# The opening of a two-model kernel taken tile by tile, the first modulation's shifts as one-column products on TensorE

**Trace summary.** One profiled execution on the slowest core, in us unless ns is written; L12 is line 12 of the kernel. 1 busy time (PEld: TensorE's weight loads), 2 busy tenths in 40 slices (PEclk: granted clock), 3 DMA queues, 4 the chain that ended last, 5 costly groups with the idle time before them and its releaser, 6 DMA issues.

```text
span 1925.7 us, 37216 instructions
## 1 busy us (share of the span) xinstructions
PE 1876.5 (97%) x15630; PEld 1795.4 (93%) x15630; DVE 1419.0 (74%) x2600; ACT 1047.9 (54%) x1665; POOL 23.1 (1%) x36
## 2 busy tenths in 40 slices
PE   6999999999999999999999999999999999999998
PEld 5999999999999999999999988889999988899998
DVE  7887686778768887777766568896766689867665
ACT  3664565454446745654544434765655456656554
POOL 0100000000002000000000000000000000000000
PEclk7999999999999999999999999999999999999999
DMA  8556645458654565546465534332655344325552
GB/s 324 197 197 239 219 165 209 175 219 299 256 212 145 192 233 206 207 163 215 183 239 193 206 140 176 110 114 87 235 193 194 131 155 149 113 88 197 197 192 93
DMA packets 52770, 358.98 MB, mean 186 GB/s; under 512 B 5995, under 2 KB 8651, under 8 KB 9980
## 3 DMA queue, kind: packets, MB, share of 16 engines
q1 hardware_dynamic: 52476, 356.54, 51.5%
q10 hardware_dynamic: 128, 0.07, 0.0%
HBM read 355.41 MB, written 1.08 MB: 185 GB/s over the span
## 4 chain that ended last, share of the span: by engine, by line
PE 85%; DVE 8%; ACT 4%; issue 1%; DMA 1%; SPq 0%; DVEq 0%; ACTq 0%
PE projected L488 40%; PE projected L1584 19%; PE mixed L488 8%; PE mixed L1584 6%; DVE cth L2055 1%; DVE cacc L2055 1%; DMA w_mod<-in_first_ada_dram 1%; PE projected L1638 1%; PE mixed L1804 1%; PE mixed L1737 1%; PE mixed L1710 1%; PE mixed L568 1%; PE mixed L581 1%; PE mixed L648 1%; PE mixed L1726 1%
## 5 line engine op out<-in xcount | busy, mean ns | idle before, releaser
L405 DVE TENSOR_TENSOR w_lo<-raw,w_hi 128x1024 fp32r<-128x1024 f32 x340 | 408.6, 1226 | 181.5 <-ACT w_hi L774 180.1
L774 ACT ACTIVATE w_hi<-raw 128x1024 fp32r<-128x1024 f32 x338 | 349.5, 1058 | 282.0 <-PE projected L488 221.2
L488 PE MATMUL projected<-u_hi,w_hi 128*128 128x256 f32 x1728 | 483.9, 280 | 2.7 <-DVE u_lo L993 2.7
L488 PE MATMUL projected<-u_lo,w_hi 128*128 128x256 f32 x1728 | 478.2, 277 | 0.0
L488 PE MATMUL projected<-u_hi,w_lo 128*128 128x256 f32 x1728 | 478.1, 277 | 0.0
L488 PEld LDWEIGHTS projected<-u_hi,w_hi 128*128 128x128 f32 x1728 | 324.7, 188 | 7.1 <-issue 6.2
L488 PEld LDWEIGHTS projected<-u_lo,w_hi 128*128 128x128 f32 x1728 | 324.9, 188 | 0.0
L488 PEld LDWEIGHTS projected<-u_hi,w_lo 128*128 128x128 f32 x1728 | 324.8, 188 | 0.0
L1526 DVE TENSOR_TENSOR w_lo<-raw,w_hi 128x1024 fp32r<-128x1024 f32 x200 | 241.2, 1224 | 100.2 <-ACT w_hi L1886 100.2
L1886 ACT ACTIVATE w_hi<-raw 128x1024 fp32r<-128x1024 f32 x200 | 207.6, 1059 | 116.4 <-PE projected L1584 99.3
L1584 PE MATMUL projected<-u_hi,w_hi 128*128 128x256 f32 x960 | 267.8, 279 | 3.2 <-DVE w_lo L1526 3.2
(11 more groups left out here) (409 smaller groups left out, 3845.4 us busy)
## 6 DMA issues: line engine op xcount, KB each, us to landing
raw<-in_stream_dram SPq DMA_DIRECT2D x324, 1024.0 KB, 4.9
w_mod<-in_first_ada_dram SPq DMA_DIRECT2D x8, 1024.0 KB, 14.9
band<-bias_rows SPq DMA_DIRECT2D x1, 3072.0 KB, 13.7
x<-in_xT_dram SPq DMA_DIRECT2D x1, 1024.0 KB, 4.8
out_dram<-uf SPq DMA_DIRECT2D x4, 256.0 KB, 2.5
tri<-in_tri_dram SPq DMA_DIRECT2D x2, 384.0 KB, 4.1
c<-in_c_dram SPq DMA_DIRECT2D x1, 512.0 KB, 6.5
mask<-in_mask_dram SPq DMA_DIRECT2D x1, 384.0 KB, 25.5
```

The costliest lines, as they stand in the source:

```text
L405: eng.tensor_tensor(part(w_lo, step, half), raw_half(step, half), part(w_hi, step, half).bitcast(F32), ALU.subtract).then_inc(s_lo_dve, 1)
L488: m = pe.matmul(out, a, b, start=start and n == 0, stop=stop and n == 2, **kw)
L774: act.activation(part(w_hi, step, half), raw_half(step, half), ACT.Copy).then_inc(s_hi, 1)
```

**Old kernel.**

| what | value |
|---|---|
| median of 3 runs | 1928.18 us (1928.1 to 1929.62) |
| the profiled execution | 1927.84 us, span 1925.7 us |
| TensorE busy over the span | 1876.5 us, 97% |
| VectorE, ScalarE busy | 1419.0 us (74%), 1047.9 us (54%) |
| ScalarE's rounding of a half chunk (w_hi<-raw), from 0 to 75 us | 1050 ns |
| one third step of u on VectorE (u_lo), one on ScalarE (u_hi) | 482 ns, 510 ns |
| LDWEIGHTS of 128 columns and of 16 in the first projections | 188 ns and 94 ns |
| last product that made the variance of x ends | 15.8 us |
| first chunk of v begins on TensorE (behind 4 idle turns) | 47.67 us |

**Task.**

```python
c_act = jax.nn.silu(c)                       # c: (1, 1024)
h = layer_norm(x)                            # x: (1, 256, 1024)
for l in range(DEPTH):
    ada = (c_act @ w_ada[l] + b_ada[l])[:, None, :]
    sh1, sc1, g1, sh2, sc2, g2 = jnp.split(ada, 6, axis=-1)
    u = h * (1.0 + sc1) + sh1
    y = mixer(u, w_in[l], ...)               # z = u @ w_in, then q, k, v, gates, attention
    ...
```

**Change tried.** The first modulation is laid out anew: chunk i holds the weights of shift tile i (as stationary operands) and of scale tile i (as rows for VectorE's dot). The shift of a tile is eight accumulated one-column fp32 products on TensorE, with a column of silu(c) that comes by a small transfer of its own. VectorE makes one dot a chunk in place of two. Each tile's fold, u, q/k products and gate products follow in a loop over the tiles; the gate products stood behind all of q/k's first chunk before. The first chunk of w_in is loaded ahead of all 8 modulation chunks, its split is made ahead, and the nine idle products ahead of q/k become two behind each of the first five tiles.

```diff
@@ -513,13 +513,14 @@
                     if KT - 1 in tiles:
                         m.then_inc(s_used, 1)
 
-        def project_first(step, x, ready, idle=0):
+        def project_first(step, x, ready):
             out = bank(step)
             split(step, 1)
-            keep_busy(pe, out, ident, idle)
             slot = MAIN1.index(step) % SPLIT
             hi, lo = (w[:, slot, :].rearrange("p (h k n) -> p h k n", h=2, k=KT) for w in (w_hi, w_lo))
             for kt in range(KT):
+                if ready == 0 and kt + 1 < KT:
+                    k["project_shift"](pe, kt + 1)
                 pe.wait_ge(s_u, ready + kt + 1)
                 for half in range(2):
                     m = product(out[:, half * T:(half + 1) * T], (hi[:, half, kt, :], lo[:, half, kt, :]),
@@ -527,6 +528,18 @@
                                 skip_group_check=True)
                     if kt == KT - 1:
                         m.then_inc(s_used, 1)
+                if ready == 0:
+                    if kt == 0:
+                        pe.wait_ge(s_gw_lo, 1)
+                    project_gate(kt)
+                    if kt < 5:
+                        keep_busy(pe, PB[3], ident, 2)
+
+        def project_gate(kt):
+            m = product(MB[0][0:4 * MH, 0:T], (wgate_hi[:, kt, :], wgate_lo[:, kt, :]),
+                        (u_hi[:, kt, :], u_lo[:, kt, :]), kt == 0, kt == KT - 1)
+            if kt == KT - 1:
+                m.then_inc(s_gt, 1)
 
         def project_tokens(step, x):
             out = bank(step)
@@ -597,14 +610,13 @@
         for step in PLAN1:
             kind, N, l, i = local(step)
             if kind == "gate":
-                pe.wait_ge(s_gw_lo, l + 1)
-                for kt in range(KT):
-                    m = product(MB[0][0:4 * MH, 0:T], (wgate_hi[:, kt, :], wgate_lo[:, kt, :]),
-                                (u_hi[:, kt, :], u_lo[:, kt, :]), kt == 0, kt == KT - 1)
-                m.then_inc(s_gt, 1)
+                if l:
+                    pe.wait_ge(s_gw_lo, l + 1)
+                    for kt in range(KT):
+                        project_gate(kt)
             elif kind == "qk":
                 if i == 0:
-                    project_first(step, (u_hi, u_lo), 16 * l, 0 if l else 9)
+                    project_first(step, (u_hi, u_lo), 16 * l)
                 else:
                     if i == 4:
                         pe.wait_ge(s_used, done(("v", 4 * l + 3)))
@@ -779,7 +791,7 @@
                 for n in due(MAIN1, step):
                     round_weights(n)
             if kind == "u":
-                for kt in range(KT):
+                for kt in range(KT) if N else ():
                     act.wait_ge(s_uf, 8 * N + kt + 1)
                     act.activation(u_hi[:, kt, :], sq[:, kt, :], ACT.Identity, bias=fold[:, 1, kt:kt + 1])\
                        .then_inc(s_uh, 1)
@@ -984,7 +996,7 @@
                     rest_weights(n)
             vec = vecs[:, l]
             if kind == "u":
-                for kt in range(KT + 1):
+                for kt in range(KT + 1) if N else ():
                     if kt < KT:
                         dve.scalar_tensor_tensor(out=sq[:, kt, :], in0=cen[:, kt, :], scalar=fold[:, 0, kt:kt + 1],
                                                  in1=rstd[:], op0=ALU.mult, op1=ALU.mult).then_inc(s_uf, 1)
@@ -2365,7 +2377,9 @@
...
-    dots = place("x_dots", [P, 2 * KT], 73)
+    dots = place("x_dots", [P, KT], 73)
+    c_col = place("c_col", [P, KT], 74)
+    cact_col = place("cact_col", [P, KT], 75)
     x = place("x", [P, KT, T], 84)
...
     s_dve, s_act = k["sems"]["s_dve"], k["sems"]["s_act"]
     s_w = [sem(f"x_weights_landed{i}") for i in range(KT)]
+    s_ccol, s_shift = sem("condition_column_ready"), sem("x_shifts_projected")
...
+    def project_shift(pe, i):
+        pe.wait_ge(s_w[i], 16)
+        for j in range(KT):
+            m = pe.matmul(k["MB"][1 + i % 2][:, i:i + 1], w[:, i, j * P:(j + 1) * P], cact_col[:, j:j + 1],
+                          start=j == 0, stop=j == KT - 1)
+        m.then_inc(s_shift, 1)
+
+    k["project_shift"] = project_shift
+
     def sync(sp):
         sp.dma_start(x[:], A["xT"]).then_inc(s_x, 16)
         sp.dma_start(c[:], A["c"].to_broadcast([P, D])).then_inc(s_c, 16)
+        sp.dma_start(c_col[:], A["c_col"]).then_inc(s_ccol, 16)
         sp.dma_start(vecs[:], A["vec1"]).then_inc(s_in, 16)
         sp.dma_start(k["ident"][:], A["ident"]).then_inc(s_in, 16)
         sp.dma_start(onehot[:], A["onehot"]).then_inc(s_in, 16)
         sp.dma_start(rel[0:BUCKETS, :], A["rel"]).then_inc(s_in, 16)
         k["load_gates"](sp)
+        k["load_raw"](sp, 0)
         for i in range(KT):
-            if i == KT // 2:
-                k["load_raw"](sp, 0)
             sp.dma_start(w[:, i, :], A["first_ada"][i]).then_inc(s_w[i], 16)
 
     def tensor(pe):
@@ -2406,14 +2430,19 @@
         m.then_inc(s_var, 1)
         pe.wait_ge(s_in, 64)
         pe.matmul(psum[2][0:AH, :], rel[:], onehot[:], start=True, stop=True).then_inc(s_row, 1)
+        pe.wait_ge(s_ccol, 17)
+        project_shift(pe, 0)
 
     def scalar(act):
         act.wait_ge(s_c, 16)
         act.activation(k["cact"][:], c[:], ACT.Silu).then_inc(s_c, 1)
+        act.wait_ge(s_ccol, 16)
+        act.activation(cact_col[:], c_col[:], ACT.Silu).then_inc(s_ccol, 1)
         act.preload_act_table_set(LOG_EXP)
         for n in range(2):
             act.wait_ge(s_cen, n + 1)
             act.activation(sq[:, 4 * n:4 * n + 4, :], cen[:, 4 * n:4 * n + 4, :], ACT.Square).then_inc(s_sq, 1)
+        k["round_first"](act)
         act.wait_ge(s_var, 1)
         act.wait_ge(s_const, 5)
         act.activation(lnv[:], psum[1][:, 0:T], ACT.Ln, bias=k["eps"][:, 0:1]).then_inc(s_act, 1)
@@ -2422,9 +2451,12 @@
         act.activation(rstd[:], lnv[:], ACT.Exp, scale=-0.5).then_inc(s_rstd, 1)
         act.wait_ge(k["sems"]["s_small"], 32)
         act.activation(wgate_hi[:], wgate[:, 0], ACT.Copy).then_inc(k["sems"]["s_gw_hi"], 1)
-        k["round_first"](act)
         act.wait_ge(s_row, 1)
         act.activation(bias_row[:], psum[2][0:AH, :], ACT.Copy).then_inc(s_rowc, 1)
+        for kt in range(KT):
+            act.wait_ge(k["sems"]["s_uf"], kt + 1)
+            act.activation(k["u_hi"][:, kt, :], sq[:, kt, :], ACT.Identity, bias=fold[:, 1, kt:kt + 1])\
+               .then_inc(k["sems"]["s_uh"], 1)
 
     def vector(dve):
         pad = TAPS1 // 2
@@ -2444,27 +2476,42 @@
             dve.tensor_tensor(cen[:, part, :], x[:, part, :], mean, ALU.subtract).then_inc(s_cen, 1)
         dve.wait_ge(s_cen, 2)
         dve.wait_ge(s_c, 17)
+        steps = k["dve_steps"]
+
+        def rest(kt):
+            dve.wait_ge(k["sems"]["s_uh"], kt + 1)
+            dve.scalar_tensor_tensor(out=k["u_lo"][:, kt, :], in0=sq[:, kt, :], scalar=fold[:, 1, kt:kt + 1],
+                                     in1=k["u_hi"][:, kt, :].bitcast(F32), op0=ALU.add,
+                                     op1=ALU.subtract).then_inc(k["sems"]["s_u"], 1)
+
         for i in range(KT):
-            if i == KT // 2:
+            dve.wait_ge(s_w[i], 16)
+            part = w[:, i, HALF:CHUNK]
+            dve.tensor_tensor_reduce(out=part, in0=part, in1=k["cact"][:], scale=1.0, scalar=0.0, op0=ALU.mult,
+                                     op1=ALU.add, accum_out=dots[:, i:i + 1]).then_inc(s_dve, 1)
+            if i == 0:
+                k["rest_first"](dve)
+                dve.wait_ge(s_in, 64)
+            dve.wait_ge(s_shift, i + 1)
+            dve.tensor_tensor(fold[:, 1, i:i + 1], k["MB"][1 + i % 2][:, i:i + 1], vecs[:, 0, V_ADA + i:V_ADA + i + 1],
+                              ALU.add).then_inc(s_dve, 1)
+            dve.wait_ge(s_dve, 3 * i + 2)
+            dve.scalar_tensor_tensor(out=fold[:, 0, i:i + 1], in0=dots[:, i:i + 1], scalar=1.0,
+                                     in1=vecs[:, 0, V_ADA + KT + i:V_ADA + KT + i + 1], op0=ALU.add,
+                                     op1=ALU.add).then_inc(s_dve, 1)
+            dve.wait_ge(s_dve, 3 * i + 3)
+            if i == 0:
+                dve.wait_ge(s_rstd, 1)
+            dve.scalar_tensor_tensor(out=sq[:, i, :], in0=cen[:, i, :], scalar=fold[:, 0, i:i + 1], in1=rstd[:],
+                                     op0=ALU.mult, op1=ALU.mult).then_inc(k["sems"]["s_uf"], 1)
+            if i == 0:
                 dve.wait_ge(k["sems"]["s_gw_hi"], 1)
                 dve.tensor_tensor(wgate_lo[:], wgate[:, 0], wgate_hi[:].bitcast(F32), ALU.subtract)\
                    .then_inc(k["sems"]["s_gw_lo"], 1)
-            dve.wait_ge(s_w[i], 16)
-            for half in range(2):
-                part = w[:, i, half * HALF:(half + 1) * HALF]
-                dve.tensor_tensor_reduce(out=part, in0=part, in1=k["cact"][:], scale=1.0, scalar=0.0, op0=ALU.mult,
-                                         op1=ALU.add, accum_out=dots[:, 2 * i + half:2 * i + half + 1])\
-                   .then_inc(s_dve, 1)
-            if i == KT - 2:
```

(18 more changed lines are left out.)

**Estimate beforehand.** Transfers and VectorE, then TensorE, were taken to bound the kernel where the change acts. Tiles of 4.5 us plus a 3 us split put v near 52 us, not 47.67, 4 to 5 us late: 1933 us, range 1926 to 1946.

**Outcome.** The edit cost 1.1% of the run time.

The changed kernel takes 1950.34 us (median of 4 runs, 1948.63 to 1950.7) against 1928.54 us before (4 runs of the same chip). The ratio is 1.0112, 95% interval [1.01, 1.0124]: 21.8 us slower. The profiled execution has a span of 1946.8 us against 1925.7.

The account below looks back on a forecast made before the run.

Parts of the forecast that it names:

- the half clock: TensorE's clock in the new tile loop: at half, each tile costs some 3 us more, up to 20 in all; expected mostly high.
- A tile's time: One round of the new loop, shift products to idle products: 4.5 us a tile, 4.0 without idle products.
- folds, sq, u_lo and hand-overs: VectorE's part of a tile's chain: folds and semaphores 0.4 us, sq (scaled tile) 0.4, u_lo (its low part) 0.5.
- the nine products: A tile's q/k and gate products on TensorE: 1.0 us, at the 0.115 us each of the gate block.
- The price of a one-column product: Shift products on TensorE: 0.21 us each, 1.7 us a tile, against 0.24 for an idle product with the same weight loads.
- The rival: One-column products at 0.11 us: tile 3.65 us, v near 46.3 us, kernel 1926.8 us; faster by over 0.2% had chance 0.08.
- The first u_lo: Start of the tile loop: the first tile's low part comes near 22 us, behind variance, split and one dot.
- The split of v's chunk: Ahead of v, after the eighth u_lo at 49 us: ScalarE and VectorE split its chunk, no longer hidden, 3 us more.
- The kernel before: Before the change, VectorE waits for chunks until 24 us; v begins at 47.67 us.
- the expected gain: Removed ahead of v: one of two dots a chunk, a 2.36 us split, nine idle products, the 2.77 us gate block.

**Why the prediction was wrong: the clock was taken as mostly high.**

The prediction was 1933 us, within 1926 to 1946; the kernel took 1950.34. It had priced the half clock, as an addition of up to 20 us, but expected the clock to be mostly high, for which it gave no reason, and so left the addition out of the sum and, at 1933 + 20 = 1953 us, out of the range. That is the step that failed: from 20 to 65 us the granted clock was 0.61 on average, and the low clock cost 13.4 us.

**The main cause.** TensorE's clock first falls to half inside the one-column shift products, at 19.5 us, and is back only for stretches until v begins, and TensorE sits in a serial chain that every tile passes: shift products (TensorE), the two folds, the scaling called sq and the low part u_lo (VectorE), then the tile's q/k and gate products (TensorE). With the shift products streaming 128 columns in place of one, and the count, weights and order of the products unchanged, the granted clock was 1.00 throughout and the kernel took 1936.57 us in place of 1950.34, so the clock is 13.4 of the 21.8 us, each kernel set against the runs before of its own chip. The wider product gains nothing by itself: at full clock a tile takes 4.91 us with it and 4.81 us with one column. The other 8.4 us are the order of the loop at full clock, of which the prediction, with 1933 against 1928.2, had 4.8. With each shift also moved one tile earlier, so that TensorE doesn't wait for VectorE, it took 1925.27 us, 11.0 us less by the same reckoning. With both dots of a chunk put back on VectorE and the loop over the tiles kept, it took 1931.27 us: 18.7 of the 21.8 us go with the shift products on TensorE, and following tile by tile costs 3.1.

| shift products | in the changed order | one tile earlier |
|---|---|---|
| 1 column | +21.8 us | +6.6 us (runs from 1928.77 to 1942.99 us) |
| 128 columns | +8.4 us | -2.6 us |

The two parts don't simply add. Moving the one-column shifts a tile earlier gave back 15.2 us alone, more than the 11.0 at full clock, as the clock came back too: its mean over the whole run was 0.993 or more in eight of the ten runs, against 0.987 to 0.990 in the changed kernel. So 13.4 is what the low clock costs in the order of the changed kernel, and 9.2 with the shifts one tile earlier. Why TensorE's clock falls with these products and not with the wider ones stays open.

**A tile's time.** It was put at 4.5 us with its two idle products. In the changed kernel the first u_lo starts at 23.03 us on the chain and the seventh at 63.33 us, so six steps take 40.3 us where the prediction had 26.5 (five of 4.5, one of 4.0). At full clock, with idle products filling the wait, a tile measured 4.81 us: 1.70 for the shift (predicted 1.7), 1.36 of folds, sq, u_lo and hand-overs (predicted 1.3), 1.32 for the nine products (predicted 1.0) and 0.44 idle (predicted 0.5). So some 2 us of the 13.8 are mis-sized terms, above all the nine products behind a wait (with 128 columns and the shifts one tile earlier, no wait stands ahead of them and they took 1.06 us), and 12 us are the clock.

**The price of a one-column product.** It was put at 0.21 us, 1.7 us a tile, from idle products of 128 columns. At full clock it is 1.69 to 1.70 us a tile; at half clock 3.22. With 128 columns it is 1.80. So narrowing the stream from 128 columns to one saves 0.1 us of a tile, and costs the clock. The Trainium skill, "TensorE: Matmul & The Clock Gate", section "LDWEIGHTS (loading the stationary operand)", puts a load's nanoseconds at its columns divided by 1.2. At full clock the trace agrees: eight products of two loads each would be 1.71 us by that estimate and took 1.69 to 1.70; at half clock they took 3.22.

**The rival.** The way to a faster kernel was a one-column product at 0.11 us, half of the figure. No tile showed it; the lowest was 1.69 us for eight, 0.21 each.

**The first u_lo** was put near 22 us, behind variance, split and one dot; it started at 23.03 us. The shifts of two tiles also stood ahead of it and were not in that list: at 4.88 us, the second mostly at half clock, they kept VectorE waiting 0.84 us for the first and 0.70 us for the second. With 128 columns the second wait was gone and the first u_lo started at 22.76 us.

**The split of v's chunk** was put at 3 us behind the last u_lo, as the last wait ahead of v. In the changed kernel it took that (from 64.39 to 67.44 us), but was not the last wait: TensorE's own products for the last two tiles, at half clock, ended at 67.72 us, and v began at 68.16 behind four idle turns. With 128 columns the split was the last wait, and v started 0.04 us after it.

**The kernel before** was said to wait for chunks until 24 us. The longest wait ended there, but chunks paced VectorE until 29.2 us, as its chain shows; the sum does not use the figure:

```profile
8.45 20.75 DMA w_mod<-in_first_ada_dram
```

**Where the expected gain went.** VectorE lost a dot a tile, but it was not what bounded the new loop: its idle time before a fold reached 4.87 us, all of it for TensorE's shift. With both dots back on VectorE a tile took 3.6 us, against 6.1 to 7.3 us with the one-column products in the chain.

**What to carry to other kernels.**

Before moving a dot product to TensorE as a product of one column, price it by its weight loads, since narrowing it from 128 columns to one saved only 0.1 of 1.8 us here, and read the granted clock of the stretch it falls in, as TensorE's records can be busy throughout while the clock halves. In a loop that hands a tile from TensorE to VectorE and back, issue the next tile's TensorE work ahead of the wait for this one's result: that was worth 11.0 us over eight tiles at an unchanged clock. When a case that the text prices ends beyond the range, as 1953 us did here against 1946, give the reason why it is unlikely, or widen the range.

**What the runs showed of the hardware.**

The granted clock fell from 2.4 to 1.2 GHz during unbroken TensorE work: one-column fp32 products from 17.26 us on, both TensorE rows busy for all of 19.0 to 20.0 us, clock 0.98 and then 0.50. In the kernel before it fell between 18 and 19 us (0.74 in that microsecond), when TensorE had done nothing since 16.8 us. The same products with 128 columns kept 1.00, with TensorE busy for only 3.22 to 3.64 of each 5 us from 20 to 50 us, so busy time in the records does not tell whether the clock will hold. Nor do one-column products always bring it down: with five idle products of 128 columns behind each tile's shift they ran at 1.00 from 30 to 50 us, and in the changed kernel the clock rose during them at 33 us (0.93 in that microsecond, behind 0.50). The Trainium skill, "TensorE: Matmul & The Clock Gate", section "What's actually happening", says that the gate sets the clock by how busy TensorE has recently been; these runs agree only if "busy" isn't the busy of the profile's rows.

Where the clock lies in such a stretch also differs from run to run: with each shift taken one tile earlier but one column wide, ten runs spread over 14.2 us, with mean granted clocks from 0.989 to 0.996; with 128 columns in the same order, ten runs spread over 1.7 us, all at 0.999.
